# Four of the eight row buffers of the expert layer placed where they come free inside the query projection

## What was changed

The eight row buffers are no longer one block behind the projection's tensors. Buffer 0 gets memory of its own; buffer 1 is the second half of `h2`; buffer 2 lies on the projection's raw weights, buffer 3 on the weight parts of its slot 0, and buffers 4 to 7 on the high and low parts of the activations. `back_rstd`, which stood in the second half of `h2`, gets memory of its own. GpSimd no longer adds eight to the count of used buffers after the last product; ScalarE adds two after the last block of h has been taken (n = 13), two after the product of n = 14, and four after that of n = 15. The order and number of gathers, dots and products stay the same.

```diff
+        uv_spare, back_rstd = sb("uv_spare", 2, D), sb("back_rstd", P)
         with ExitStack() as first:
+            raw = first.enter_context(nc.sbuf_tensor("wq_w", [P, SLOT, KD, P], F32))
+            w_parts = first.enter_context(nc.sbuf_tensor("wq_w_parts", [P, SLOT, 2, KD, P], F32R))
+            w_hi, w_lo = w_parts[:, :, 0], w_parts[:, :, 1]
             hi, lo = parts(nc, first, "h2", KD)
-            raw, w_hi, w_lo = (first.enter_context(nc.sbuf_tensor(f"wq_{n}", [P, SLOT, KD, P], dt))
-                               for n, dt in (("w", F32), ("w_hi", F32R), ("w_lo", F32R)))
-        uv = sb("uv_rows", ROUND, 2, D)
-        u, v = uv[:, :, 0], uv[:, :, 1]
+        uv_late = sb("uv_rows", GROUPS - 1, 2, D)
+
+
+        uv = [uv_spare[:, :, :], h2[:, 4:8].rearrange("p (a k) t -> p a (k t)", a=2), uv_late[:, 0], uv_late[:, 1],
+              *(uv_late[:, 3 + j] for j in range(4))]
+        u, v = [rows[:, 0] for rows in uv], [rows[:, 1] for rows in uv]
...
-        back_rstd = h2[:, 4, 0:P]
...
-            pool.sem_inc(used, GROUPS)
-            pool.wait_ge(done, N_QUERY)
...
-                                    out=uv[:, first + j].rearrange("p a d -> p (a d)"), out_offset=None, in_=uv_tab,
+                                    out=uv[first + j].rearrange("p a d -> p (a d)"), out_offset=None, in_=uv_tab,
...
-                        mm = nc.tensor.matmul(total[:, t % 2, half], diag[:, b], v[:, b, half * T:(half + 1) * T],
+                        mm = nc.tensor.matmul(total[:, t % 2, half], diag[:, b], v[b][:, half * T:(half + 1) * T],
...
                 if TURN_FIRST <= n < TURN_FIRST + KD:
                     take_h(n - TURN_FIRST)
+                if n == TURN_FIRST + KD - 1:
+                    act.sem_inc(used, 2)
+                elif n == N_QUERY - 2:
+                    act.wait_ge(parted, N_QUERY)
+                    act.sem_inc(used, 2)
+                elif n == N_QUERY - 1:
+                    act.sem_inc(used, GROUPS - 4)
...
-                    a.tensor_tensor_reduce(out=u[:, b], in0=u[:, b], in1=h_tok[:, t], scale=1.0, scalar=0.0,
+                    a.tensor_tensor_reduce(out=u[b], in0=u[b], in1=h_tok[:, t], scale=1.0, scalar=0.0,
```

## The computation

```python
def peer_ffn(h, wq, keys, u_tab, v_tab):
    ...
        q = (xb @ wq).reshape(T, PEER_HEADS, 2, PEER_KHALF)
        s = jnp.einsum('thpc,hpnc->thpn', q.astype(jnp.float32), keys.astype(jnp.float32))
        v1, i1 = lax.top_k(s[:, :, 0], PEER_TOPK)
        v2, i2 = lax.top_k(s[:, :, 1], PEER_TOPK)
        ...
        sc, pos = lax.top_k(cand, PEER_TOPK)
        idx = jnp.take_along_axis(cidx, pos, axis=-1)
        gate = jax.nn.softmax(sc, axis=-1)
        ug = jnp.take(u_tab, idx, axis=0)
        act = jax.nn.gelu(jnp.einsum('td,thkd->thk', xb, ug).astype(jnp.float32), approximate=False)
        vg = jnp.take(v_tab, idx, axis=0)
        return jnp.einsum('thk,thkd->td', (gate * act).astype(xb.dtype), vg)
```

## Where the time went without the edit

| | |
|---|---|
| time, median of 3 runs | 3094.12 us (3092.3 to 3095.66) |
| time of the profiled execution | 3098.37 us |
| its span | 3096.5 us |
| DMA share and traffic, 700 to 1000 us | 0.99, 402 GB/s |
| DMA share and traffic, 1300 to 1600 us | 1.01, 416 GB/s |
| gathers (L2003) | x512, 12.3 us from issue to landing (median) |
| dots (L2341) | x512, 1226 ns each; DVE idle before them for the DMA 483.4 us |
| first and last gather issued | 536.0 and 1830.5 us |
| ninth gather issued (first refill of the ring) | 550.23 us, after 3.13 us of waiting for PE |
| last routing instruction of the query stage on DVE | starts at 537.81 us, 0.42 us long |
| scores of tile 1 (L2048), then zeros (L2053) on PE | 535.89 us, 3.81 us long; 539.54 us, 1.88 us long |

### One profiled run, no edit

One profiled execution on the slowest core, in us unless ns is written; L12 is line 12 of the kernel. 1 busy time (PEld: TensorE's weight loads), 2 busy tenths in 40 slices (PEclk: granted clock), 3 DMA queues, 4 the chain that ended last, 5 costly groups with the idle time before them and its releaser, 6 DMA issues. The chain is left out here.

```text
span 3096.5 us, 41373 instructions
## 1 busy us (share of the span) xinstructions
PE 2706.2 (87%) x14406; PEld 1726.0 (56%) x14406; DVE 1807.5 (58%) x3526; ACT 1107.8 (36%) x2573; POOL 774.3 (25%) x658
## 2 busy tenths in 40 slices
PE   8979999777788788787877878999999999899998
PEld 6668768323333233233322236887866766778876
DVE  6956568666666666666644546443166744554432
ACT  5622232433443444343433333222135455322221
POOL 0311010545444545454555531000010000100000
PEclk9989999989999999999999998999999999999999
DMA  4220122999999999999999973223131111232231
GB/s 150 68 81 4 45 89 80 419 412 389 402 397 420 419 416 393 420 413 417 415 420 420 420 327 100 91 93 127 39 116 55 62 62 59 81 102 94 89 126 46
DMA packets 117168, 679.59 MB, mean 219 GB/s; under 512 B 12968, under 2 KB 16296, under 8 KB 49448
## 3 DMA queue, kind: packets, MB, share of 16 engines
q0 software_dynamic: 73728, 536.90, 42.1%
q1 hardware_dynamic: 42152, 138.76, 13.6%
q10 hardware_dynamic: 1152, 2.10, 0.2%
HBM read 672.47 MB, written 7.86 MB: 220 GB/s over the span
## 5 line engine op out<-in xcount | busy, mean ns | idle before, releaser
L2062 PE MATMUL expert_total<-uv_rows,h 128*128 128x512 f32 x2048 | 1012.1, 635 | 269.5 <-ACT h L2157 268.2
L2341 DVE CUSTOM_DVE_ANT_0 uv_rows<-uv_rows,h_tok 128x1024 f32<-128x1024 f32 x512 | 622.1, 1226 | 486.3 <-DMA uv_rows<-in_peer_uv,expert_ids 483.4
L2062 PEld LDWEIGHTS expert_total<-uv_rows,h 128*128 128x128 f32 x2048 | 382.5, 199 | 895.2 <-issue 548.4
L2003 POOL DMA_INDIRECT uv_rows<-in_peer_uv,expert_ids x512 | 641.2, 1252 | 640.2 <-PE expert_total L2062 535.7
L2152 ACT ACTIVATE expert_acts<-expert_dots 128x1 f32<-128x1 f32 x512 | 103.7, 203 | 684.2 <-DVE expert_dots L2341 679.6
L293 PE MATMUL ffn_in_out<-ffn_h_hi,ffn_in_w_hi 128*128 128x512 f32 x702 | 281.3, 401 | 12.8 <-DVE ffn_in_w_lo L380 12.8
L294 PE MATMUL ffn_in_out<-ffn_h_lo,ffn_in_w_hi 128*128 128x512 f32 x702 | 279.6, 398 | 0.0
L295 PE MATMUL ffn_in_out<-ffn_h_hi,ffn_in_w_lo 128*128 128x512 f32 x702 | 279.3, 398 | 0.0
L372 DVE TENSOR_TENSOR ffn_in_w_lo<-ffn_in_w,ffn_in_w_hi 128x1024 fp32r<-128x1024 f32 x86 | 105.4, 1226 | 213.7 <-ACT ffn_in_w_hi L323 213.7
L2157 ACT ACTIVATE h<-const_sb,expert_weights 128x128 f32<-128x128 f32 x512 | 205.5, 401 | 16.7
L323 ACT CAST ffn_in_w_hi<-ffn_in_w 128x1024 fp32r<-128x1024 f32 x86 | 90.2, 1048 | 267.2 <-PE ffn_in_out L295 253.1
(11 more groups left out here) (494 smaller groups left out, 4237.4 us busy)
## 6 DMA issues: line engine op xcount, KB each, us to landing
ffn_in_w<-in_ffn_w_in SPq DMA_DIRECT2D x86, 512.0 KB, 3.5
mix_w<-in_w_in SPq DMA_DIRECT2D x39, 512.0 KB, 3.5
ffn_out_w<-in_ffn_w_out SPq DMA_DIRECT2D x7, 1408.0 KB, 6.0
last_w<-in_ffn_w_out SPq DMA_DIRECT2D x7, 1408.0 KB, 6.2
w_in<-in_w_in SPq DMA_DIRECT2D x19, 512.0 KB, 3.5
uv_rows<-in_peer_uv,expert_ids POOLq DMA_INDIRECT x512, 12.3
wq_w<-in_peer_wq SPq DMA_DIRECT2D x15, 512.0 KB, 3.5
w_out_w<-in_w_out SPq DMA_DIRECT2D x16, 256.0 KB, 2.8
```

The costliest lines, as they stand in the source:

```text
L2003: nc.gpsimd.indirect_dma_start(out=uv[:, first + j].rearrange("p a d -> p (a d)"), out_offset=None, in_=uv_tab, in_offset=bass.IndirectOff ...
L2062: mm = nc.tensor.matmul(total[:, t % 2, half], diag[:, b], v[:, b, half * T:(half + 1) * T], start=False, stop=False)
L2341: a.tensor_tensor_reduce(out=u[:, b], in0=u[:, b], in1=h_tok[:, t], scale=1.0, scalar=0.0, op0=ALU.mult, op1=ALU.add, accum_out=dot[:, b:b ...
```

## A guess before measuring

The prediction took the DMA engines to bound the kernel from first gather to last: about 10 us from the earlier stream, less half a microsecond at the first refill, net 9.5 us, giving 3,084.6 us, range 3,081.5 to 3,089.5.

## Timing with the edit

Change in run time: -0.41%.

| | before | after |
|---|---|---|
| time, median | 3094.2 us (6 runs) | 3081.03 us (3078.49 to 3082.82, 6 runs) |
| ratio to before | 1 | 0.9959, 95% interval 0.9949 to 0.9969 |
| time of the profiled execution | 3098.37 us | 3082.82 us |
| its span | 3096.5 us | 3080.6 us |

The kernel became 12.7 us faster by the ratio (0.0041 x 3094.2), with 9.6 to 15.8 us as the interval.

A forecast was written before the change was run, and what follows sets the result against it.

The forecast's parts named there:

- The bound: Expert stage, first gather to last: DMA engines bound it, share 1.02 with rows streaming, 0.01 in the ten microseconds before.
- The first issue: End of the query stage: buffers 0 and 1 gathered from about 525.5 us, where the first gather was at 535.98.
- Four buffers of stream: Start of the row stream: the eighth buffer lands near 549.7 us instead of 560, about 10 us earlier.
- The gap at the first refill: Ninth gather, delayed by PE's scores and zeros to about 544.3 us, rows at 550.1: half a microsecond lost.
- the eighth rows: First round of gathers: rows of the eighth buffer land near 549.7 us instead of 560.
- The net: Whole kernel: 9.5 us faster, 3,084.6 us; chance of faster by over 0.2% put at 0.81.
- The rival way to a slower kernel: Query stage: early descriptor writing and landing rows stretch routing and last products, holding the ring back: 3,101 us; slower 0.05.

## Looking back

### Why the prediction had the cause right and the gain too small

**The main cause.** The gain comes from the earlier start of a stream of row gathers that bounds the expert stage from the first gather to the last. With the first two gathers issued after the fourteenth of sixteen product blocks and two more after the fifteenth, the eighth dot (VectorE's product of the eighth buffer's rows with h) starts 8.5 us earlier, counted from the same instruction in the query stage's last block, and the kernel took 3081.03 us in place of 3094.2. With the new places of the buffers kept and the early issue taken out, the kernel was back at 0.9993 of the time before (0.9984 to 1.0002). With the first gather held back by a wait, so that the eighth dot came 5.6 us later than before, it was 4.9 us slower (2.2 to 7.7). Early or late, the start carries over to the end.

**The bound was read rightly.** The prediction took the DMA engines to bound the expert stage, as their share was 1.02 once the rows came and 0.01 in the ten microseconds ahead of that. After the change the same ten microseconds show 0.81, and from there on 1.01: the idle stretch was filled. Nothing of it was taken back later: from the eighth to the last dot it was 1283.8 us before and 1279.7 after.

**The first issue came 1.2 us later than forecast.** The prediction put the first gather at 525.5 us on the axis of the kernel before; it came at 524.94 + 1.80 = 526.7. The timeline shows where 0.8 us of it went: GpSimd's copy of the 16 ids ran 0.98 us, from 522.84 to 523.82, and VectorE's subtraction of two SBUF tensors ran from 522.54 to 523.77; before the change the same copy took 0.20 us, at 534.67, and in the two runs whose start was held back by a wait it took 0.20 us with VectorE idle. The copy before the change, and in the run with the new places held back:

```profile
534.67 0.20 POOL L1994 COPY expert_ids<-expert_idx 128x16 uint32 x1 [97.31 <-PE expert_total L2027]
```

```profile
541.42 0.20 POOL L1998 COPY expert_ids<-expert_idx 128x16 uint32 x1 [102.99 <-PE score_out L2052]
```

The Trainium skill (page "SBUF — State Buffer", section "SBUF: two separate sides") says that a VectorE operation with two SBUF inputs and a GpSimd operation that reads SBUF lock each other out of a shared pair of ports for a whole instruction. The trace agrees: the copy ends within 0.05 us of the subtraction, and it is short where no such operation runs.

**Four buffers of stream were counted as 10 us and are 8.5.** The first issue moved by 9.2 us (536.0 to 526.7 on one axis), and 0.7 us more went between the first issue and the eighth dot, which took 24.76 us in place of 24.05. The windows of three microseconds point the same way: after the change the DMA moved 374 and 388 GB/s in its first two at a share near 1, and 418 to 426 only from 537 us on; before, the first such window had 396 and the next 423. First after the change, then before:

```profile
528.00:531.00 3.00, 3.00 (x15) 2.48 (x14) 2.90 (x16) 0.00 (x0) 1.84 (x2) 1.00 0.98 374
531.00:534.00 3.00, 2.15 (x12) 1.60 (x10) 2.31 (x9) 0.70 (x3) 0.61 (x1) 1.00 1.01 388
```

```profile
540.00:543.00 3.00, 1.42 (x4) 0.35 (x2) 1.17 (x2) 0.00 (x0) 2.39 (x3) 1.00 0.98 396
543.00:546.00 3.00, 1.70 (x4) 0.68 (x4) 1.01 (x3) 0.90 (x3) 2.39 (x3) 1.00 1.03 423
```

So the early part of the stream ran slower than the later one; what slowed it was not tried.

**The gap at the first refill did not come.** The prediction took off half a microsecond because PE's scores would delay the ninth gather to 544.3 us. It was issued at 543.87 + 1.80 = 545.7, later still, and yet the DMA share was 1.00 to 1.01 in each stretch of three microseconds from 534 to 549: the stream was still at work on the first eight when it was issued. The eighth dot itself stood at 549.70 + 1.80 = 551.5 us, 1.8 us later than the prediction had the eighth rows, so the later stream covered the later refill and nothing was lost.

**The net was 9.5 us, the measured gain 12.7 (9.6 to 15.8), and 10.8 (6.8 to 15.2) in a second measurement.** The median of 3081.03 us lies half a microsecond below the range's lower end of 3,081.5, and the forecast 3,084.6 us are 3.6 us above it. The two terms of the sum, 10 us for the earlier stream and half a microsecond lost at the refill, came out as 8.5 and nothing. With these sizes the forecast would have been 1 us further off, so part of its closeness is luck; what it lacked is the surplus of the time over the shift of the eighth dot, which it put at nothing and which measured 4.2 us here and 2.9 in the second measurement. The surplus is not an effect of the buffers' places on the stream that the traces show: from the eighth to the last dot the old places gave 1283.8 us in one kernel and 1277.8 in another that only started later, the new ones 1279.3 to 1281.7, and both kinds, started late, took the same time within their intervals (1.0013 and 1.0016). Behind the last dot the five traces with the new places took 1250.9 to 1251.7 us and the two with the old ones 1252.7 and 1253.6; a part of the surplus may lie there, but the equal times of the two late starts do not show a lasting one. What stays open is whether starting early is worth 3 to 5 us more than the shift of the eighth dot. All three measurements with early gathers came out above it (12.7 us for a shift of 8.5 and 10.8 for 7.9 with four gathers early, 10.8 for 5.6 with two), and for the first and the third the shift is outside the interval; no run shows where those microseconds arise.

**The rival way to a slower kernel did not happen.** The prediction's worst case was that descriptor writing on GpSimd and landing rows stretch VectorE's routing and the last products. VectorE was busy for 9.10 us of the ten microseconds from 525 to 535, against 9.14 before, and from the first half's last routing instruction to the subtraction in the last block that serves as the mark it was 13.3 us in both traces (523.93 to 537.24, and 522.14 to 535.44).

### What to carry to other kernels

Where a DMA stream bounds a stage from its first transfer to its last, a microsecond of earlier start is about a microsecond of time, and the place to look is the stretch ahead of it in which the DMA share is near zero. It can be enough to free a part of the ring of buffers early, best with the next releases before that part has run dry: with two buffers early it did run dry, for some 3 us, and 5.6 of the 8.5 us of shift were still kept. Compare two traces from a mark just ahead of the change, and take differences of a few microseconds in a long stream for chance until a second trace of the same arrangement has been seen.

### What the runs showed of the hardware that was not expected

- The time from the eighth to the last of 512 gathers differs by up to 6 us, 1277.8 to 1283.8 us, over seven traces of six kernels with the same number of buffers, order and bytes. By an estimate from 2.49 us a buffer (7.47 us for three, from 542.23 to 549.70 us after the change) 504 buffers need about 1255 us, so some 23 to 29 us of every stream go in stretches in which the DMA runs below that pace; the kernel before shows one from 700 to 720 us, with a share of 0.88 and 343 GB/s in its windows. What makes them longer or shorter was not tried.
- The first GpSimd copy of ids, 16 words a partition, took 0.98 us in each of the four traces in which it was issued beside VectorE's weight subtraction (both traces of the change, that with two gathers early, that with the new places alone), and 0.20 us in the three in which it was not.
- After the change the DMA share stood at 0.98 to 1.01 for the first six microseconds of full work at 374 to 388 GB/s; the level from 537 to 549 us is 418 to 426. A share near 1 alone does not say that the stream runs at its full rate.
